# A decoder-layer kernel: row scales' diagonal in one tensor product, down blocks summed in every second unit, ten extra products on a tile of ones before the first real one

### What is the reference?

```python
def rmsnorm(x, g):
    return x * rsqrt(mean(x * x, axis=-1) + 1e-6) * g

def swiglu(x, w_gate, w_up, w_down):
    return (silu(x @ w_gate) * (x @ w_up)) @ w_down

f = swiglu(rmsnorm(h, ffn1_pre_g), ffn1_w_gate, ffn1_w_up, ffn1_w_down)   # FFN1
h = h + 0.5 * rmsnorm(f, ffn1_post_g)
...                       # token mixing (gating group and attention group), then cross-attention to 256 memory tokens
f = swiglu(rmsnorm(h, ffn2_pre_g), ffn2_w_gate, ffn2_w_up, ffn2_w_down)   # FFN2
h = h + 0.5 * rmsnorm(f, ffn2_post_g)
out = rmsnorm(h, final_norm_g)
```

### What does the change do?

The change has five parts. (1) `diagonal` builds the four scaled identities with one broadcasting `tensor_tensor` over 128x512 instead of four `tensor_scalar` of 128x128. (2) Around it the order of VectorE and ScalarE work is changed: the tensor `t4` and its halves come later, `t1`'s halves come behind the diagonals, and ScalarE squares the last four row tiles without a break. (3) TensorE, before it waits for the constants, runs ten matmuls of 128x512 on a tile of ones into bank 0, which is overwritten later; GpSimd fills the tile first. (4) A down block is loaded, summed and stored at units 2, 3, 4, 6, 8, ... 20 instead of at units 2 to 12. (5) In FFN2 the splits of the weight blocks are put at other places among the steps of a chunk.

```diff
--- before.py
+++ after.py
@@ -171,6 +171,8 @@
 
         ones, diagonals = spread[:, 3, 0:P], spread[:, 1, :]
 
+        warm = left_ring[:, LEFTS - 1, 0, :]
+
         x_in = a["x"]
         steps_dram = nc.dram_tensor("down_steps", [P, len(DOWN_ORDER), CHUNKS, 2, BANK], F32, kind="Internal").ap()
 
@@ -194,6 +196,9 @@
         for u in range(2, UNITS):
             products += [(u, 2), (u, 6), (u, 5), (u, 7)] + [(u + 1, 1)] * (u + 1 < UNITS) + [(u, 4), (u, 3)]
         NUMBER = {p: q for q, p in enumerate(products)}
+
+        SUMMED_AT = [2, 3] + list(range(4, UNITS - 1, 2))
+        assert len(SUMMED_AT) == CHUNKS
 
         def left_slot(q):
 
@@ -530,10 +535,10 @@
                 unit_load(u)
                 if u % 2 == 0:
                     lefts_store(u // 2 - 2)
-                if u - 3 < CHUNKS:
-                    rights_store(u - 3)
-                if u - 2 < CHUNKS:
-                    raw_load(u - 2)
+                if u - 1 in SUMMED_AT:
+                    rights_store(SUMMED_AT.index(u - 1))
+                if u in SUMMED_AT:
+                    raw_load(SUMMED_AT.index(u))
 
             def load_resid(m):
                 t = TILES[m]
@@ -598,7 +603,7 @@
             sp.wait_ge(stored_out, 32)
 
 
-        CONSTANT_STEPS = 8
+        CONSTANT_STEPS = 9
         own_steps = [CONSTANT_STEPS]
 
         def after(pool, op):
@@ -619,12 +624,13 @@
 
         @block.gpsimd
         def _(pool):
+            pool.memset(warm.bitcast(F32), 1.0).then_inc(own_result, 1)
             pool.memset(half_pow[:, :], -0.5).then_inc(own_result, 1)
             pool.memset(ident[:, :], 0.0).then_inc(own_result, 1)
             pool.memset(ident_bf[:, :], 0.0).then_inc(own_result, 1)
             pool.memset(causal_neg[:, :], 0.0).then_inc(own_result, 1)
             pool.memset(ones, 1.0).then_inc(own_result, 1)
-            pool.wait_ge(own_result, 5)
+            pool.wait_ge(own_result, 6)
             for m in (ident, ident_bf):
                 pool.affine_select(out=m[:, :], in_=m[:, :], compare_op=ALU.not_equal, fill=1.0, base=0,
                                    pattern=[[-1, P]], channel_multiplier=1).then_inc(own_result, 1)
@@ -693,9 +699,9 @@
                         for s in range(4):
                             hid_sum(u // 2 - 1, s)
                     block_sum(u, m)
-                if u - 2 < CHUNKS:
+                if u in SUMMED_AT:
                     for s in range(4):
-                        down_sum(u - 2, s)
+                        down_sum(SUMMED_AT.index(u), s)
             for s in range(4):
                 hid_sum(CHUNKS - 1, s)
 
@@ -842,22 +848,19 @@
             first_left_hi(0, 3)
             for b in range(2, 4):
                 block_hi(b)
+            act.wait_ge(ffn["first"], 1)
             for b in range(4):
                 first_left_hi(1, b)
             for t in range(4):
                 x_square(t)
             act.wait_ge(norm0["t_raw"], 2)
             t_hi("t2", t_raw("t2"))
-            t_hi("t1", t_raw("t1"), -1.0)
-            for t in range(4, 6):
+            for t in range(4, NT):
                 x_square(t)
             row_copied(0)
-            for t in range(6, NT):
-                x_square(t)
+            t_hi("t1", t_raw("t1"), -1.0)
             for q in range(2):
                 next_left_hi(q)
-            act.wait_ge(norm0["t_raw"], 3)
-            t_hi("t4", t_raw("t4"))
             first_gate(0)
             first_gate(1)
             row_copied(1)
@@ -869,6 +872,8 @@
             act.wait_ge(norm0["t3"], 1)
             t_hi("t3", b22_raw[:, :, :])
             next_left_hi(4)
+            act.wait_ge(norm0["t_raw"], 3)
+            t_hi("t4", t_raw("t4"))
 
 
             def gate_in_place(i, quarter, number):
@@ -1145,7 +1150,7 @@
             half_hi(own_norm, 2 * NORM3 + 1)
             own_square_h(NORM3, 1)
             load_gains(own_norm, "ffn2_post_g", "final_norm_g")
-            for n in range(N_GU[1], N_DOWN[0] + 1):
+            for n in range(N_GU[1], N_DOWN[0]):
                 next_hi(n)
             act.wait_ge(own_norm["rstd_h"], NORM3 + 1)
             rstd_n = rstd[:, H_COL + 2 * NORM3:H_COL + 2 * NORM3 + 1]
@@ -1158,14 +1163,14 @@
                     act.wait_ge(ffn2["hid"], j - 1)
                 act.activation(own_gate[:, j % 2, :], bank(2 + j % 2)[:, 0:COLS], ACT.Silu, scale=rstd_n)\
                    .then_inc(ffn2["gate"], 1)
-                for n in range(ahead + 3 * j, min(ahead + 3 * j + 2, len(stream))):
+                for n in range(ahead + 3 * j, min(ahead + 3 * j + 2, len(stream))) if j else (N_DOWN[0],):
                     next_hi(n)
                 act.wait_ge(ffn2["turned"], j + 1)
                 if j >= 2:
 
                     act.wait_ge(ring_used, used(N_DOWN[j - 2]))
                 act.activation(own_hid_hi[:, j % 2, :], bank(4 + j % 2)[:, 0:COLS], ACT.Copy).then_inc(ffn2["hid_hi"], 1)
-                for n in range(ahead + 3 * j + 2, min(ahead + 3 * j + 3, len(stream))):
+                for n in range(ahead + 3 * j + 2 * (j > 0), min(ahead + 3 * j + 3, len(stream))):
                     next_hi(n)
             own_square_y(NORM4, 0, ffn2["half"], 1)
             own_square_y(NORM4, 1, ring_used, used(len(stream) - 1))
@@ -1259,24 +1264,22 @@
             first_left_lo(0, 3)
             block_lo(2)
             block_lo(3)
+            for n in range(2):
+                first_left_lo(1, n)
             minus_t1_raw()
-            for n in range(4):
+            for n in range(2, 4):
                 first_left_lo(1, n)
             dve.wait_ge(norm0["t_raw"], 1)
             dve.tensor_tensor(t_raw("t2"), b22_raw[:, :, :], t_raw("t1"), ALU.add).then_inc(norm0["t_raw"], 1)
-            dve.wait_ge(norm0["t_raw"], 2)
-            dve.tensor_tensor(t_raw("t4"), block_raw(2), t_raw("t2"), ALU.subtract).then_inc(norm0["t_raw"], 1)
-            dve.wait_ge(norm0["t_raw"], 3)
 
             def diagonal(half):
                 dve.wait_ge(own_result, CONSTANT_STEPS)
                 if half:
                     dve.wait_ge(norm0["spread"], half)
                 dve.wait_ge(norm0["rstd_h"], half + 1)
-                for j in range(4):
-                    t = 4 * half + j
-                    done = dve.tensor_scalar(diagonals[:, j * P:(j + 1) * P], ident[:, :], rstd[:, NT + t:NT + t + 1], None, ALU.mult)
-                done.then_inc(norm0["diagonals"], 1)
+                scales = rstd[:, NT + 4 * half:NT + 4 * half + 4]
+                dve.tensor_tensor(diagonals.rearrange("p (j c) -> p j c", c=P), ident[:, :].unsqueeze(1).to_broadcast([P, 4, P]),
+                                  scales.unsqueeze(2).to_broadcast([P, 4, P]), ALU.mult).then_inc(norm0["diagonals"], 1)
 
             def first_scaled(t):
 
@@ -1295,13 +1298,14 @@
                                   bank(SECOND_BANKS[c, t]), ALU.mult).then_inc(ffn["hid"], 1)
 
             diagonal(0)
+            dve.wait_ge(norm0["t_raw"], 2)
+            dve.tensor_tensor(t_raw("t4"), block_raw(2), t_raw("t2"), ALU.subtract).then_inc(norm0["t_raw"], 1)
             t_lo("t2", 1, t_raw("t2"))
-            t_lo("t1", 2, t_raw("t1"), -1.0)
             first_scaled(0)
             diagonal(1)
+            t_lo("t1", 2, t_raw("t1"), -1.0)
             for q in range(2):
                 next_left_lo(q)
-            t_lo("t4", 3, t_raw("t4"))
             first_hid(0)
             first_hid(1)
             first_scaled(1)
@@ -1309,8 +1313,10 @@
                 next_left_lo(q)
             first_hid(2)
             first_hid(3)
-            t_lo("t3", 4, b22_raw[:, :, :])
+            t_lo("t3", 3, b22_raw[:, :, :])
             next_left_lo(4)
+            dve.wait_ge(norm0["t_raw"], 3)
+            t_lo("t4", 4, t_raw("t4"))
             QUARTER = {2: (0, "c11", product_1, "p1"), 7: (3, "c22", sum_3, "u3"), 3: (1, "c12", sum_2, "u2")}
             HID_ORDER = {2: 0, 7: 1, 4: 2, 3: 3}
             for q, (u, p) in enumerate(products):
@@ -1612,7 +1618,6 @@
             rstd_n = rstd[:, H_COL + 2 * NORM3:H_COL + 2 * NORM3 + 1]
 
 
-            ahead = N_DOWN[0] + 1
             next_lo(N_GU[1] + 1)
             for j in range(CHUNKS):
                 dve.wait_ge(ffn2["gate"], j + 1)
@@ -1620,13 +1625,12 @@
                     dve.wait_ge(ffn2["turned"], j - 1)
                 dve.scalar_tensor_tensor(own_hid[:, j % 2, :], bank(2 + j % 2)[:, COLS:2 * COLS], rstd_n,
                                          own_gate[:, j % 2, :], ALU.mult, ALU.mult).then_inc(ffn2["hid"], 1)
-                block_ahead = range(ahead + 3 * j, min(ahead + 3 * j + 3, len(stream)))
-                for n in block_ahead[:1] if j else (N_DOWN[0],):
-                    next_lo(n)
+                if j < CHUNKS - 1:
+                    next_lo(N_DOWN[j])
                 dve.wait_ge(ffn2["hid_hi"], j + 1)
                 dve.tensor_tensor(own_hid_lo[:, j % 2, :], bank(4 + j % 2)[:, 0:COLS],
```

(7 more changed lines are left out.)

### What did one profiled run look like?

How to read it: one execution, slowest core, us unless ns; L and a number is a source line. 1 busy time by engine, 2 the same in 40 slices (tenths; PEclk the granted TensorE clock), 3 DMA queues, 4 the chain that set the end, 5 groups by cost and what they waited for, 6 DMA issues and landing times.

```text
span 1004.7 us, 11823 instructions; the slowest of 8 cores (1000.5 to 1004.7 us)
## 1 busy us (share of the span) xinstructions
PE 974.6 (97%) x4552; PEld 801.8 (80%) x4552; DVE 659.9 (66%) x591; ACT 480.9 (48%) x617; POOL 324.6 (32%) x265
## 2 busy tenths in 40 slices
PE   4999999999999999999999999999999999999996
PEld 3778888888888888878888888888877788877885
DVE  3899767867866655664565426775373578569885
ACT  5763333334333333353446224644464576468773
POOL 0388869779764544402000000552000002010000
PEclk9999999999999999999999999999999999999999
DMA  8546668577634224368985427534552299999940
GB/s 258 202 158 240 212 249 304 202 269 290 213 116 158 90 68 140 135 191 260 319 284 190 168 91 244 188 106 100 180 193 84 77 279 287 313 343 324 356 158 21
DMA packets 55352, 202.37 MB, mean 201 GB/s; under 512 B 5248, under 2 KB 5760, under 8 KB 45440
## 3 DMA queue, kind: packets, MB, share of 16 engines
q1 hardware_dynamic: 53712, 196.37, 57.8%
q10 hardware_dynamic: 1584, 5.24, 2.5%
HBM read 160.70 MB, written 40.89 MB: 201 GB/s over the span
## 4 chain that ended last, share of the span: by engine, by line
PE 86%; ACT 4%; DVE 3%; POOL 3%; DMA 2%; issue 1%; SPq 0%; ACTq 0%; POOLq 0%; DVEq 0%
PE ps L1642 27%; PE ps L1643 27%; PE ps L1644 27%; PE ps L1874 1%; DMA b_raw<-in_x_t 1%; ACT square_out L768 1%; DMA ring_def<-in_w_in_q 1%; PE ps L1893 1%; DVE spread L1278 1%; ACT rights L811 1%; PE ps L1885 1%; DVE ring_def_r L1187 1%; POOL sums L617 1%; ACT b_raw L808 1%; POOL rstd L618 0%
## 5 line engine op out<-in xcount | busy, mean ns | idle before, releaser
L1642 PE MATMUL ps<-rights,left_ring 128*128 128x512 f32 x624 | 245.2, 393 | 14.3 <-DVE rights L1222 13.6
L1644 PE MATMUL ps<-rights,left_ring 128*128 128x512 f32 x624 | 244.2, 391 | 0.0
L1643 PE MATMUL ps<-rights,left_ring 128*128 128x512 f32 x624 | 244.1, 391 | 0.0
L1642 PEld LDWEIGHTS ps<-rights,left_ring 128*128 128x128 f32 x624 | 118.1, 189 | 40.0 <-issue 15.2
L1643 PEld LDWEIGHTS ps<-rights,left_ring 128*128 128x128 f32 x624 | 118.0, 189 | 25.1 <-issue 0.5
L1644 PEld LDWEIGHTS ps<-rights,left_ring 128*128 128x128 f32 x624 | 117.8, 189 | 24.4
L1251 DVE TENSOR_TENSOR left_ring<-block_sums,left_ring 128x512 fp32r<-128x512 f32 x80 | 83.5, 1051 | 16.9 <-ACT left_ring L835 16.8
L1251 DVE TENSOR_TENSOR left_ring<-unit_raw,left_ring 128x512 fp32r<-128x512 f32 x60 | 76.1, 1269 | 22.9 <-ACT left_ring L835 22.9
L835 ACT ACTIVATE left_ring<-unit_raw 128x512 fp32r<-128x512 f32 x60 | 37.3, 630 | 101.2 <-PE ps L1644 60.3
L647 POOL TENSOR_TENSOR block_sums<-unit_raw 128x512 f32<-128x512 f32 x40 | 59.3, 1482 | 45.1 <-DVE left_ring L1251 45.1
L835 ACT ACTIVATE left_ring<-block_sums 128x512 fp32r<-128x512 f32 x80 | 49.9, 625 | 32.0 <-PE ps L1644 32.0
(11 more groups left out here) (424 smaller groups left out, 2257.6 us busy)
## 6 DMA issues: line engine op xcount, KB each, us to landing
ring_def<-down_steps SPq DMA_DIRECT2D x25, 512.0 KB, 8.8
unit_raw<-in_ffn_w_gate SPq DMA_DIRECT2D x22, 512.0 KB, 7.2
unit_raw<-in_ffn_w_up SPq DMA_DIRECT2D x22, 512.0 KB, 7.2
down_raw<-in_ffn_w_down SPq DMA_DIRECT2D x11, 1024.0 KB, 5.9
down_steps<-down_sums SPq DMA_DIRECT2D x11, 1024.0 KB, 5.8
down_steps<-hid_sums SPq DMA_DIRECT2D x11, 768.0 KB, 6.2
ring_def<-in_ffn_w_gate_up SPq DMA_DIRECT2D x7, 1024.0 KB, 14.6
ring_gh<-down_steps SPq DMA_DIRECT2D x12, 512.0 KB, 7.4
```

Of the source, the lines that this page charges most:

```text
L1642: pe.matmul(dst, lh, rh, start=first, stop=False, skip_group_check=read_on_the_way)
L1643: pe.matmul(dst, lh, rl, start=False, stop=False, skip_group_check=read_on_the_way)
L1644: return pe.matmul(dst, ll, rh, start=False, stop=last, skip_group_check=read_on_the_way)
```

### How fast was the old version?

| | |
|---|---|
| median of 3 runs | 1005.22 us (1005.15 to 1005.54) |
| profiled execution: its time | 1006.41 us |
| its span on the slowest core (core 0) | 1004.7 us |
| spans of the 8 cores | 1000.5 to 1004.7 us |
| TensorE matmuls (PE) busy | 974.6 us, 97% |
| VectorE (DVE) busy | 659.9 us, 66% |
| ScalarE (ACT) busy | 480.9 us, 48% |
| GpSimd (POOL) busy | 324.6 us, 32% |
| PE in the chain that ended last | 86% |

### Did it help?

The edit hardly moved the run time (-0.43%).

| | before | changed |
|---|---|---|
| median of the runs | 1005.22 us | 1001.11 us |
| profiled execution: its time | 1006.41 us | 1001.11 us |
| spans of the 8 cores | 1000.5 to 1004.7 us | 996.1 to 999.3 us |

The ratio is 0.9957, 95% interval 0.9943 to 0.9970: the change makes the kernel faster by 4.3 us (3.0 to 5.7).

What follows compares the result with a forecast made beforehand. The prediction took the kernel to be bound by TensorE, busy 97% of the span. Its terms summed as 1005.2 - 3.7 - 1.5 = 1000.0 us, with a range of 998.0 to 1002.2.

Steps and rivals of the forecast that it cites:

- the row scales' second spread: TensorE's wait before the second spread and the slow clock behind it: 4.0 us together with the first spread, 3.7 kept.
- FFN2: TensorE idles 2.47 us from 900 to 950 us; new places of the splits bring the first chunk forward, 1.5 us.
- the ten products: At the start, slow first matmuls cost 2.0 us; nothing counted, one chance in eight that these are won.
- the down blocks: Down blocks in every second unit relieve GpSimd and VectorE where TensorE doesn't wait: nothing gained.
- the gap of 2.1 us: TensorE's wait before the second spread: the diagonal should be ready by about 53 us, removing 2.1 us.
- another of 0.2 us: TensorE's wait at the first spread, to be removed: 0.2 us.
- a slow clock of 1.7 us: Behind the second spread's gap the granted clock is 0.93 over 25 us; about 1.7 us should vanish.
- new waits: Behind the second spread, VectorE is busy 24.90 of 25 us, so part may return: 3.7 kept of 4.0 us.
- The rival: In FFN2, VectorE delivers nine later chunks 0.6 us late each, costing 5.4 us, ending at 1007 us; slower 0.03.

### Why was the prediction right, and where a step of it missed?

The prediction was 1000.0 us, made of 3.7 us at the row scales' second spread, 1.5 us in FFN2, and nothing for the ten products and for the down blocks. Measured were 1001.11 us against 1005.22, ratio 0.9957 (0.9943 to 0.9970), 4.3 us faster. The direction and the two places were right; the sum was 0.9 us too large, and its terms were off by more, in both directions: the spread kept 2.3 us of its 3.7, FFN2 gave 2.1 instead of 1.5, and the spacing of the down blocks was worth something.

**The main cause.** TensorE works 97% of the time in one program order, and in two places that the change reaches it stood still for work that was ready too late. Ahead of unit 2 it waited 2.1 us for a diagonal of row scales; in FFN2 1.8 us for the hidden blocks of the first two chunks (a wait of 0.7 us for a rounded rest stayed). Counted from each core's first real matmul, the start gained 4.5 us by the first product of unit 2, gave back 2.2 us inside unit 2, and FFN2 gained 2.1 us: 4.5 us by the last matmul, the mean of the cores. What lasts of the start comes from the wide product: with it alone in the old order, 2.3 us were left behind unit 2, as in the changed kernel; with the four small products in the new order, 0.5 us. That the slowest core keeps it hangs on the spaced down blocks: with the wide product alone and a down block in every unit, the kernel took 0.9999 of the time before. With FFN2's part alone the kernel took 0.9981 of the time before (1.9 us less), which confirms that place by itself.

**The spread: right mechanism, too small a gain ahead and a misjudged loss behind.** It was forecast that one wide product and the new order would have the diagonal ready in time, and that the gap of 2.1 us, another of 0.2 us and a slow clock of 1.7 us would go. They went: the diagonal took 0.69 us instead of 2.91 and TensorE did not wait. But the gap at the first spread, read on the slowest core as 0.2 us, was 0.5 to 1.3 us on five other cores; and the slow clock was there on five cores of eight, the other three waiting 0.7 us for VectorE instead. So the start gained 0.8, 2.3 and 1.4 us at the three places, 4.5 us and not 4.0. With the four small products kept in the new order, the second wait came back on six cores (0.8 to 2.1 us), 2.0 us were won by the first product of unit 2, and the kernel took 0.9969. With the wide product alone in the old order no core waited at the second spread, and 2.4 us were won. The two add up at the start. Behind unit 2 they do not: 0.5 and 2.3 us are left of them, and 2.3 us with both. What the new order adds at the start is what unit 2 takes back. No run has the wide product, FFN2's part and the spaced down blocks in the old order, so whether the new order is worth anything in the time is open.

**What came back behind it: the term that was mis-sized.** The forecast set aside 0.3 us for new waits, with VectorE busy 24.90 of 25 us in that stretch. It was 2.2 us: TensorE waited 0.6 to 1.4 us (mean 1.0) at the third product of unit 2, for a copy that ScalarE makes only behind the rounding of t4 (one of the summed blocks of x that the products use), and 0.7 us at its last product, for VectorE's gate; the other 0.5 us lies at the edges of the two waits (0.16 us each by which the listed length of the matmul before overlaps the next start, and 0.08 us by which the first one behind is longer). Moving t4 forward did not win it back. With t4's halves ahead of the first gates both waits vanished, and TensorE waited 1.5 to 3.9 us for VectorE's first hidden block instead; the kernel took 0.9975. VectorE is busy 99.6% of that stretch, so the end of it can come earlier by little more than the work that is taken off VectorE. The wide product takes 2.2 us off (0.69 us instead of 2.91), close to the 2.3 us that last. This is an argument that fits the numbers; by it this term should have been 2.2 us and not 3.7.

**FFN2: undersized.** 1.5 us were forecast, 2.1 measured. TensorE's idle time from 900 to 950 us fell from 2.47 to 0.77 us. The timeline shows why. In the kernel before, ScalarE splits a down block (`ring_a_r`) ahead of the first gate (`own_gate`), and VectorE is on its third split in a row when the second chunk's hidden block is due:

```profile
904.42 1.90 ACT L777 ACTIVATE ring_a_r<-ring_gh 128x2048 fp32r<-128x2048 f32 x1
...
907.63 0.47 ACT L1159 ACTIVATE own_gate<-ps,rstd 128x256 f32<-128x256 f32 x1
...
916.75 2.28 DVE L1187 TENSOR_TENSOR ring_def_r<-ring_def,ring_def_r 128x2048 fp32r<-128x2048 f32 x1
918.95 0.48 DVE L1621 SCALAR_TENSOR_TENSOR own_hid<-ps,rstd,own_gate 128x256 f32<-128x256 f32 x1
```

In the changed kernel the gate comes first, and one split fewer stands ahead of the second hidden block:

```profile
903.62 0.47 ACT L1164 ACTIVATE own_gate<-ps,rstd 128x256 f32<-128x256 f32 x1
904.00 1.91 ACT L783 ACTIVATE ring_a_r<-ring_gh 128x2048 fp32r<-128x2048 f32 x1
...
912.88 0.48 DVE L1626 SCALAR_TENSOR_TENSOR own_hid<-ps,rstd,own_gate 128x256 f32<-128x256 f32 x1
```

The rival, that VectorE's shorter lead would make later chunks late, did not come true: from the third chunk on TensorE's lead over the kernel before stays at 4.5 us to the end.

**The ten products: nothing, as forecast.** Without them the kernel took 0.9955 of the time before, with them 0.9957. They run from 1.4 us to between 5.5 and 6.0 us, TensorE then stands still 4.1 to 6.8 us, and on every core the first real products start 0.43 us apart for some 2 to 5 us, with them and without. They did raise the clock on six of eight cores, at 4.8 to 6.7 us, but it was back at the lower level by 8.2 to 10.1 us, before the real work or with its first product; on the other two it did not rise in time at all. In the Trainium skill, the page "TensorE: Matmul & The Clock Gate" (section "Part 1: The HAM clock gate") says that the clock falls back behind idle time and that the number of slow matmuls is "run-variable"; the traces agree, with the fall on these six cores, and with 5 to 14 slow steps per core in one execution of the kernel before.

**The down blocks: the step that failed.** It was forecast that spacing them gives nothing, because TensorE shows no wait in that stretch. That was true of the profiled execution of the kernel before, but only just: with nothing but FFN2's part changed, and TensorE no earlier, one core of eight waited 1.3 us between 160 and 250 us. With a down block in every unit but all else changed, four of eight cores waited 0.3 to 1.2 us between 200 and 250 us, and the kernel took 0.9967 (0.9955 to 0.9980). With the wide diagonal alone three cores waited 1.3 to 1.9 us between 130 and 250 us, and the time was that of before, 0.9999 (0.9989 to 1.0009), although 2.4 us had been won at the start: the mean span fell by 1.2 us, the longest one did not. No core of the four kernels with spaced down blocks waited there. On one of the four cores that waited with a down block in every unit and all else changed, the DMA queue stood behind GpSimd's sums (11.4 us at the longest), a weight block was issued 10.2 us later than with the spaced blocks and took 3.5 us longer, ScalarE waited 8.1 us for it, and the copy that TensorE needed came last. The late block alone does not decide it, as the queue of the kernel before stood behind the sums as well (9.9 us) without a wait of TensorE. The waits, and that the spacing removes them, are shown. What they cost, 1.0 us by two ratios whose intervals overlap and 1.5 us by the slowest cores of the runs, is an estimate.

### What carries over to other kernels?

When a wait of the busiest engine is removed, look at who feeds it in the next few microseconds: a feeder that is busy nearly all of that stretch gives back part of the gain, here 2.2 of 4.5 us, and what lasts is near the work that was taken off the feeder (2.2 us), not what a new order brought forward. A stage without waits in one profile may have no slack: compare all cores, and read what the in-order DMA queue itself waits for, since the slowest core sets the time. Extra work that is to raise the clock must not be followed by a long idle time: here the clock rose on six cores and was down again before the real work. No run tried extra work that reaches up to it.

### What did the runs show of the hardware?

A gap of the same 2.1 us before the second spread did not always cost the clock. In one execution of the kernel before, five of eight cores then ran matmuls 0.43 us apart for 1.7 to 3.4 us, and three did not; with FFN2's part alone it was five and three again. Core 2 of the kernel before kept the clock, with this window from 50 to 75 us:

```profile
50.00:75.00 25.00, 22.14 (x95) 17.44 (x94) 24.87 (x24) 15.25 (x22) 20.86 (x14) 1.00 0.43 158
```

The three cores of the kernel before that kept the clock waited 0.7 us for VectorE a little later, so the lost clock cost up to 0.7 us less than its slow matmuls took. From 0 to 25 us the granted clock of the kernel before reads 1.00 on every core, although the starts of the first matmuls lie 0.43 us apart: ahead of the first rise only the starts tell. In the changed kernel the same window reads 0.86 or 0.93 on the six cores where the ten products had raised the clock.

The wide diagonal took 0.69 us at 51.35 us, and 5.03 us at 40.62 us, beside a GpSimd subtraction (`b_raw`) that started 0.13 us before it:

```profile
40.49 4.62 POOL L665 TENSOR_TENSOR b_raw<-b_raw 128x2048 f32<-128x2048 f32 x1
40.62 5.03 DVE L1281 TENSOR_TENSOR spread<-ident,rstd 128x512 f32<-128x512 f32 x1 [1.27 <-POOL rstd L660]
```

VectorE ends 0.54 us behind GpSimd, less than its 0.69 us elsewhere, so it stood still for nearly all of the subtraction. The same held the other way round in the kernel before: GpSimd's power of four columns took 3.08 us from 40.22 us on, beside VectorE's subtraction for `t4` (40.12 us, 2.29 us), ending 0.89 us behind it, and 1.03 us once `t4` had been moved behind the diagonal. In the Trainium skill, the page "SBUF — State Buffer" (section "SBUF: two separate sides") says that the two engines share a pair of ports, which a VectorE instruction with two inputs in SBUF needs against a GpSimd one that reads SBUF, and calls it an exclusive lock, held for the whole instruction by whoever starts first; the traces agree, with both pairs of numbers.
